# Two-layer diffusion trunk on one core: two modulation units of the second layer move into the probabilities' memory, and the sample's router logits move behind the prompt's output projection

**Profile.** One profiled execution on the slowest core, in us unless ns is written; L12 is line 12 of the kernel. 1 busy time (PEld: TensorE's weight loads), 2 busy tenths in 40 slices (PEclk: granted clock), 3 DMA queues, 4 the chain that ended last, 5 costly groups with the idle time before them and its releaser, 6 DMA issues.

```text
span 1273.4 us, 13823 instructions
## 1 busy us (share of the span) xinstructions
PE 1174.6 (92%) x5485; PEld 514.1 (40%) x5485; DVE 283.2 (22%) x681; ACT 187.6 (15%) x441; POOL 56.4 (4%) x68
## 2 busy tenths in 40 slices
PE   4999999999888989899989999999998989888998
PEld 2445463343333434243334454643433434343333
DVE  1156441201020210101233443312020110102013
ACT  1234221100000101001022341210000101000010
POOL 0513000000000000000011100000000000000000
PEclk9999999999999999999999999899999999999999
DMA  9959999999999999999993679789999999999996
GB/s 376 340 207 353 419 419 427 428 415 431 426 429 429 428 428 429 429 428 428 416 393 85 262 263 424 305 366 421 376 428 428 428 429 428 429 429 429 428 429 256
DMA packets 58495, 494.07 MB, mean 388 GB/s; under 512 B 5314, under 2 KB 6482, under 8 KB 27732
## 3 DMA queue, kind: packets, MB, share of 16 engines
q1 hardware_dynamic: 55408, 485.85, 91.9%
q0 software_dynamic: 2864, 7.46, 1.8%
q10 hardware_dynamic: 180, 0.17, 0.0%
HBM read 490.69 MB, written 3.16 MB: 388 GB/s over the span
## 4 chain that ended last, share of the span: by engine, by line
PE 65%; DMA 25%; issue 3%; DVE 2%; POOL 2%; ACT 2%; SPq 1%; POOLq 0%; DVEq 0%
PE bank L1050 40%; DMA ring<-in_w_gate 10%; PE bank L825 9%; DMA ring<-in_w_up 9%; PE bank L835 3%; PE bank L1020 3%; PE bank L1011 3%; DMA ring<-in_w_in_ab 2%; PE bank L794 2%; DMA ring<-in_w_down 2%; PE bank L772 2%; DMA ring<-in_w_mod 1%; DMA gbuf<-gate_rows 1%; PE bank L1100 1%; POOL hss L672 1%
## 5 line engine op out<-in xcount | busy, mean ns | idle before, releaser
L1050 PE MATMUL bank<-ring,hT 128*64 128x512 f32 x2816 | 638.9, 609 | 63.8 <-issue 29.2
L1050 PEld LDWEIGHTS bank<-ring,hT 128*64 128x64 f32 x2816 | 213.9, 140 | 464.3 <-issue 462.5
L825 PE MATMUL bank<-ring,hT 128*128 128x512 f32 (+1 forms) x352 | 148.3, 580 | 3.9 <-DMA ring<-in_w_in_ab 2.4
L825 PEld LDWEIGHTS bank<-ring,hT 128*128 128x128 f32 x352 | 66.6, 192 | 79.6 <-issue 76.3
L1803 DVE TENSOR_TENSOR work<-work,bank 128x512 f32<-128x512 f32 x56 | 38.5, 688 | 188.6 <-PE bank L1020 188.4
L1796 DVE TENSOR_TENSOR work<-work,bank 128x512 f32<-128x512 f32 x32 | 22.0, 688 | 238.5 <-PE bank L1050 238.5
L1837 DVE COPY work<-bank 128x512 f32<-128x512 f32 x16 | 11.1, 691 | 228.9 <-PE bank L1050 212.4
L1011 PE MATMUL bank<-work 128*128 128x128 f32 x512 | 60.4, 277 | 0.0
L1011 PEld LDWEIGHTS bank<-work 128*128 128x128 f32 x512 | 59.3, 194 | 0.0
L835 PE MATMUL bank<-ring,work 128*128 128x512 f32 x128 | 56.5, 595 | 0.7 <-DVE work L1624 0.7
L1354 ACT ACTIVATE hT<-bank 128x512 f32<-128x512 f32 x32 | 19.0, 595 | 250.3 <-PE bank L1100 250.3
(11 more groups left out here) (211 smaller groups left out, 668.0 us busy)
## 6 DMA issues: line engine op xcount, KB each, us to landing
ring<-in_w_gate SPq DMA_DIRECT2D x64, 2048.0 KB, 17.2
ring<-in_w_up SPq DMA_DIRECT2D x56, 2048.0 KB, 17.2
ring<-in_w_down SPq DMA_DIRECT2D x56, 2048.0 KB, 16.9
ring<-in_w_mod SPq DMA_DIRECT2D x23, 2048.0 KB, 12.5
work<-in_w_up SPq DMA_DIRECT2D x8, 2048.0 KB, 20.9
ring<-in_w_in_c SPq DMA_DIRECT2D x6, 2048.0 KB, 21.1
ring<-in_w_in_ab SPq DMA_DIRECT2D x4, 2048.0 KB, 21.5
ring<-in_w_down SPq DMA_DIRECT2D x8, 1024.0 KB, 16.8
```

The costliest lines, as they stand in the source:

```text
L825: ins = pe.matmul(b[:, 0:n], hT[:, c, t * P:(t + 1) * P], w[:, c, 0:n], start=c == 0, stop=c == DC - 1)
L1050: ins = pe.matmul(bank[banks[j]][64 * e:64 * e + 64, :], lhs[:, 4 * h + c, 64 * e:64 * e + 64], weights(e, c, j), start=(h, c) == (0, 0), ...
```

**Starting point.**

| what | value |
|---|---|
| median of 3 runs | 1276.59 us (1275.26 to 1279.63) |
| span of the profiled execution | 1273.4 us |
| PE busy | 1174.6 us, 92% |
| DVE, ACT, POOL busy | 283.2, 187.6, 56.4 us |
| DMA | 494.07 MB, mean 388 GB/s |
| chain that ended last | PE 65%, DMA 25%, issue 3% |
| second layer's dense stage | about 645 to 824 us of the span |

**Reference program.**

```python
# shift, scale, gate for attention; shift, scale, gate for the experts: 6 x 1024 columns
sh, sc, g, shf, scf, gf = split(silu(c) @ w_mod[l] + b_mod[l], 6)    # for prompt and sample
h = rmsnorm(x) * norm_mix * (1 + sc) + sh
q, k, v = split(h @ w_in_c, 3)                                       # 1024 x 3072
o = attention(rmsnorm(q), rmsnorm(k), v)     # sample: cached keys and a masked neighbourhood bias
x = x + g * (o @ w_out_c)                                            # 1024 x 1024
n = rmsnorm(x) * norm_ffn * (1 + scf) + shf
scores = softmax(n @ w_router)               # top 2 in the best group of 4 become the gates
x = x + gf * sum_e gate_e * ((silu(n @ w_gate[e]) * (n @ w_up[e])) @ w_down[e])
```

**Patch.** In the second layer, units 2 and 3 of modulation group 1 no longer go through the ring: they are loaded one after the other into the memory that later holds the attention probabilities, and are used between the input projections of the sample. The units of group 2 move to earlier places, the group 1 transpose ("modT", 1) moves from turn 4 to turn 1, a prompt projection moves from turn 1 to turn 2, and four instead of two of the first expert units are loaded ahead of the other early expert loads. At the end of the stage the sample's logits and token rows move from before the prompt's second output projection to behind it; the sample's logits are copied from the bank into `lg1`. In the first layer only the table changes, since "hk" is now listed by itself.

```diff
         7: [("hT", 1, 1), ("wo", 0, 0), ("rt", 1), ("hk", 1), ("wo", 1, 0), ("rc",), ("xT",), ("mod", 1, 0, 2),   # layer 0
...
     1: {"front": [("mod", 1, 1, 1), ("in", 0, 1), ("hT", 0, 0), ("in", 1, 1), ("in", 2, 1), ("in", 3, 1)],
-        "head": [("in", 4, 1), ("in", 5, 1)],
+        "head": [("in", 4, 1), ("mod", 1, 1, 2), ("in", 5, 1), ("mod", 1, 1, 3)],
         "keys": [("in", 0, 0), ("in", 1, 0)],
-        "scores": [("in", 2, 0), ("in", 3, 0)],
+        "scores": [("mod", 1, 2, 0), ("in", 2, 0), ("mod", 1, 2, 1), ("in", 3, 0)],
         0: [("in", 4, 0)],
-        1: [("T", 0), ("in", 5, 0)],
-        2: [("mod", 1, 1, 2)],
-        3: [("mod", 1, 1, 3)],
-        4: [("modT", 1), ("mod", 1, 2, 0), ("mod", 1, 2, 1), ("wo", 0, 1)],
-        5: [("mod", 1, 2, 2), ("wo", 1, 1)],
-        (6,): [("mod", 1, 2, 3)],
-        (7,): [("modT", 2)],
-        7: [("hT", 1, 1), ("wo", 0, 0), ("rt", 1), ("wo", 1, 0), ("rc",), ("xT",),
-            ("rt", 0), ("hT", 1, 0), ("hk", 0), ("pos",)]}}
+        1: [("T", 0), ("modT", 1), ("mod", 1, 2, 2)],
+        2: [("in", 5, 0)],
+        3: [("mod", 1, 2, 3)],
+        4: [("wo", 0, 1)],
+        5: [("wo", 1, 1)],
+        (6,): [("modT", 2)],
+        7: [("hT", 1, 1), ("wo", 0, 0), ("wo", 1, 0), ("rt", 1), ("xT",), ("rc",),
+            ("rt", 0), ("hT", 1, 0), ("hk", 1), ("hk", 0), ("pos",)]}}
...
-    return shifts[0:1] + inputs[0:1] + shifts[1:2] + inputs[1:] + shifts[2:4] + scales[0:2] + out + scales[2:4]
+    return shifts[0:1] + inputs[0:1] + shifts[1:2] + inputs[1:5] + shifts[2:3] + inputs[5:] + shifts[3:4] + scales + out
+APART = [("mod", 1, 1, 2), ("mod", 1, 1, 3)]
...
+        in_probs = work[:, 11264:15360].rearrange("p (r n) -> p r n", r=2)
...
-                free = 2 * l
+                free = 4 * l
...
+                    if u == APART[0]:
+                        sp.wait_ge(filled, fill(("hT", 1, 0, 0, 1)))
+                    else:
+                        sp.wait_ge(mod_used, mods_used[APART[0]])
+                    src = a["w_mod"][l].rearrange("(p r) n -> p r n", r=8)[:, 2 * k:2 * k + 2, GC * group:GC * (group + 1)]
+                    sp.dma_start(in_probs, src).then_inc(probs_unit_loaded, 16)
...
-                    pool.wait_ge(filled, fill(("S", 1) + turn(1, BATCHES - 1) + (1,)))
+                    pool.wait_ge(max_ready, TURNS + BATCHES)
...
+                if (l, j) == (1, 0):
+                    act.wait_ge(mod_used, mods_used[APART[-1]])
...
                 modulate(l, 1, 1)          # ScalarE
-                router(l, 1)
-                token_rows(l, 1)
+                if l == 0:
+                    router(l, 1)
+                    token_rows(l, 1)
                 norm(l, 1, 0)
                 rows_transposed(l)
+                if l == 1:
+                    router(l, 1)
                 router(l, 0)
                 modulate(l, 1, 0)
                 if l == 0:
                     mod(1, 0)
+                else:
+                    token_rows(l, 1)
                 token_rows(l, 0)
```

More of the change, by code:

```diff
@@ L154, in banks_of @@
         return [("hk", l, rest[0], h) for h in range(2)]
-    if kind == "rt":
-        return [("rt", l, rest[0])] + (banks_of(l, ("hk", 1)) if rest[0] else [])
     return [(kind, l) + rest]
@@ L164, in dense_units, with ring_units @@
         return [("mod", 0, 0, k) for k in range(4)] + inputs + shifts + scales + out + [("mod", 1, 0, k) for k in range(4)]
-    return shifts[0:1] + inputs[0:1] + shifts[1:2] + inputs[1:] + shifts[2:4] + scales[0:2] + out + scales[2:4]
+    return shifts[0:1] + inputs[0:1] + shifts[1:2] + inputs[1:5] + shifts[2:3] + inputs[5:] + shifts[3:4] + scales + out
+APART = [("mod", 1, 1, 2), ("mod", 1, 1, 3)]
+def ring_units(l):
+    return [u for u in dense_units(l) if u not in APART]
 def points(l):
@@ L231, in engine @@
         if kind == "rt":
-            return ("dve", "act")[name[2]]
+            return ("dve", "act")[name[2]] if name[1] == 0 else "dve"
         if kind == "qkv":
@@ L274, in build @@
         lg = sb("lg", [P, NE])
+        lg1 = sb("lg1", [P, NE])
         ss = sb("ss", [P, 8])
@@ L368, in build @@
         ld_bias = sem("ld_bias")
+        probs_unit_loaded = sem("probs_unit_loaded")
         turns = sem("turns")
@@ L385, in build @@
         max_ready, shared, o_ready = (sem(n) for n in ("max_ready", "probs_shared", "o_ready"))
-        prompt_scored = sem("prompt_scored")
+        prompt_scored, sample_scored = sem("prompt_scored"), sem("sample_scored")
         router_scaled = sem("router_scaled")
@@ L423, in build @@
                 k += 1
-        units = dense_units(0) + dense_units(1)
-        N0 = len(dense_units(0))
+        units = ring_units(0) + ring_units(1)
+        N0 = len(ring_units(0))
         mods_used = {u: i + 1 for i, u in enumerate(u for l in range(LAYERS) for u in released(l) if u[0] == "mod")}
         unit_no = {u: i for i, u in enumerate(units)}
-        free_order = [released(l) for l in range(LAYERS)]
+        free_order = [[u for u in released(l) if u not in APART] for l in range(LAYERS)]
         place, MOE_RING = {}, []
@@ L432, in build @@
             first = list(range(SLOTS)) if l == 0 else [MOE_RING[0][(i - OUTSIDE) % SLOTS] for i in range(SLOTS)]
-            mine = dense_units(l)
+            mine = ring_units(l)
             assert sorted(mine) == sorted(free_order[l])
@@ L645, in _ @@
             more = experts(0)
-            for g in range(N0, len(units)):
+            for u in dense_units(1):
+                if u in APART:
+                    l, group, k = u[1:]
+                    if u == APART[0]:
[4 more added lines that the diff above has]
+                    sp.dma_start(in_probs, src).then_inc(probs_unit_loaded, 16)
+                    continue
+                g = unit_no[u]
                 if g < N0 + SLOTS:
@@ L777, in mod @@
                 halves = (l, group, k) == (0, 0, 3)
-                w = rows2[3 if halves else arrived(("mod", l, group, k))]
+                if ("mod", l, group, k) in APART:
+                    pe.wait_ge(probs_unit_loaded, 16 * (APART.index(("mod", l, group, k)) + 1))
+                    w = in_probs
+                else:
+                    w = rows2[3 if halves else arrived(("mod", l, group, k))]
                 if k == 0 and 3 * l + group:
@@ L934, in logits @@
                 ins.then_inc(filled, 1)
-                if t == 1:
-                    token_rows(l, 1)
             def token_rows(l, t):
@@ L1236, in router @@
                 act.wait_ge(logit_max, TT * l + 2 - t)
-                ins = act.activation(sco[:, t, :], bank_of(("rt", l, 1))[:, 0:NE] if t else lg[:, :], ACT.Exp, bias=st2[:, t:t + 1],
+                logits = bank_of(("rt", 0, 1))[:, 0:NE] if (l, t) == (0, 1) else (lg, lg1)[t][:, :]
+                ins = act.activation(sco[:, t, :], logits, ACT.Exp, bias=st2[:, t:t + 1],
                                      accum_out=st2[:, 2 + t:3 + t])
-                ins.then_inc(emptied["act"] if t else prompt_scored, 1)
+                ins.then_inc(emptied["act"] if (l, t) == (0, 1) else (prompt_scored, sample_scored)[t], 1)
             def token_rows(l, t):
@@ L1494, in prompt_rows, with shift_row @@
             def prompt_rows(l):
+                name = ("xT", l, 1)
+                dve.wait_ge(filled, fill(name))
+                dve.tensor_copy(hT[:, 4:8, 0:P], bank_of(name)[:, :].rearrange("p (c q) -> p c q", c=4)).then_inc(emptied["dve"], 1)
+            def shift_row(l):
                 name = ("rc", l)
@@ L1498, in prompt_rows @@
                 dve.tensor_copy(rc[:, :], bank_of(name)[:, 0:NE]).then_inc(emptied["dve"], 1)
-                name = ("xT", l, 1)
-                dve.wait_ge(filled, fill(name))
-                dve.tensor_copy(hT[:, 4:8, 0:P], bank_of(name)[:, :].rearrange("p (c q) -> p c q", c=4)).then_inc(emptied["dve"], 1)
             def largest_logit(l, t):
@@ L1511, in largest_logit @@
                     dve.wait_ge(*emptied_by(name))
-                then(dve.tensor_reduce(st2[:, t:t + 1], bank_of(name)[:, 0:NE] if t else lg[:, :], AX.X, ALU.max))
+                elif l == 1:
+                    dve.tensor_copy(lg1[:, :], bank_of(name)[:, 0:NE]).then_inc(emptied["dve"], 1)
+                    dve.wait_ge(*emptied_by(name))
+                logits = bank_of(name)[:, 0:NE] if (l, t) == (0, 1) else (lg, lg1)[t][:, :]
+                then(dve.tensor_reduce(st2[:, t:t + 1], logits, AX.X, ALU.max))
                 dve.tensor_scalar(st2[:, t:t + 1], st2[:, t:t + 1], -1.0, None, ALU.mult).then_inc(logit_max, 1)
@@ L1702, in router @@
                 per_token = lambda v: v.unsqueeze(2).to_broadcast([P, TT, NE])
-                dve.wait_ge(*emptied_by(("rt", l, 1)))
+                dve.wait_ge(*((sample_scored, 1) if l else emptied_by(("rt", 0, 1))))
                 dve.wait_ge(prompt_scored, l + 1)
@@ L1899, in _ @@
                 out_project(l, 0, 0)
-                largest_logit(l, 1)
```

(13 more changed lines are left out.)

**After the run.** Change in run time: +0.47%.

The kernel after takes 1285.05 us in the median, the one before 1279.53 us in the same comparison. Each median is over 15 executions. The ratio is 1.0047, with a 95% interval of 1.0036 to 1.0058: slower by about 6.0 us (5.5 us between the medians), where 3 us less had been forecast. The measured time lies above the stated range. One execution of the kernel after took 1518.26 us, at a mean granted clock of 0.75 where the others had 0.97, and is left out of the ratio.

A forecast was written before the change was run, and what follows sets the result against it. The prediction took TensorE's dense work to set the start of the experts, which then stream the same bytes. It summed 1.5 + 1.8 - 0.3 = 3 us and predicted 1273.3 us, range 1267.5 to 1278.5.

The forecast's parts named there:

- The step that failed: Second layer's attention turns: the gate row's spread, 10.46 us, holds VectorE until 777.5 us; made three turns earlier, ready in time.
- The second term that failed: Attention turns: 1.5 us back from TensorE's waits, 1.5 us for ScalarE's copies of the probabilities and 0.7 us for VectorE.
- The third term, the end of the stage: End of dense stage: sample's logits and token rows leave the path, so the prompt's logits start about 1.8 us earlier.
- Its reading that TensorE is busy 15.00 us in each 15 us: Dense stage: TensorE's work sets the experts' start; that work is moved, not removed, so only its waits can go.
- the second unit in the probabilities' memory: Modulation unit that can load only when the first was read: a cost of about 0.3 us.
- the loads in the idle DMA stretch at 685 us: New loads from 685 to 700 us: the ring is full when the experts start, so earlier filling does not end the kernel earlier.

**Why the prediction was wrong.**

The main cause of the 6.0 us is the gate row of the second layer, which came 10.6 us later than before the change (788.1 for 777.5 us) although it was computed 7.3 us earlier (752.5 for 759.8 us). (The attention part itself began 2.9 us later in this trace.) With its write put ahead of the two stores of new keys and values on GpSimd's queue, and nothing else changed, the kernel took 1.0001 of the one before (0.9985 to 1.0017) instead of 1.0047. The rest of the change comes out at about nothing: 2.6 to 2.9 us lost in the attention turns against 1.8 us gained at the end of the stage.

- The step that failed: the prediction took it that a row made earlier is also spread earlier ("made three turns earlier it should be ready in time"), and so gave the spread no chance to come later. From the ready row to the use of the spread row it had been 17.7 us (759.8 to 777.5 us), and it became 35.6 us. Of the 17.9 us more, 12.5 us lie between the ready row and its issue (752.5 to 765.3 us, where it had been 0.3 us): GpSimd's program has the two stores ahead of it, which wait for the last prompt projection, and the diff moved that projection one turn back. The write itself took 8 us more (13.92 for 5.88 us), and the spread 2.7 us less (7.76 for 10.46 us). The diff showed the first half; the prediction did not follow what GpSimd's program does ahead of the row.

- The slower write is where the expert units come in. The change loads four of them ahead instead of two, which the prediction counted as neither gain nor loss, since the ring is full in time either way. That held for the expert stage (449.9 and 450.8 us from its first product to the end). But the units were under way together with the 1 MB of stores, which landed 10.3 and 14.6 us after issue, and the 4 KB row behind them with the second one. With two units ahead, as before, the stores landed in 4.3 and 5.5 us, the row in 4.1 us, and the ratio was 1.0001 too. With the units kept and the row sent ahead of the stores, the stores took 11.9 and 15.7 us and did no harm. So either half alone cost nothing here, and the two together make the row late; with two units ahead the row issued at 771.5 us still lands, about 4.4 us later, just before the 777.0 us at which the sample's output projection wants it. The Trainium skill, "DMA: Bandwidth & Descriptors", section "Issuing engines are not separate DMA queues", says that transfers started by SyncE, ScalarE or GpSimd run on the same 16 DMA engines and interleave; the trace agrees, by the stores' 14.6 us beside the expert units and 5.5 us without.

- What a late row costs: VectorE multiplies by it before it makes the shares of the probabilities of the next prompt turn. In the kernel before TensorE already waited 0.27 us for those shares, so the row had no slack, and here TensorE stood for 5.0 us, and the work behind the wait ran at the lower of the clock's two levels, 1.2 GHz. The windows of the kernel after, 785 to 800 us (busy us of PE, PEld, DVE, ACT, POOL; granted clock; DMA):

```profile
785.00:790.00 5.00, 0.61 (x2) 0.00 (x0) 1.84 (x5) 0.00 (x0) 0.00 (x0) 0.79 1.07 380
790.00:795.00 5.00, 3.42 (x18) 2.72 (x19) 4.43 (x17) 3.03 (x11) 0.29 (x1) 0.50 0.96 386
795.00:800.00 5.00, 4.22 (x21) 3.16 (x20) 2.85 (x9) 1.84 (x5) 0.28 (x1) 0.50 0.47 154
```

  TensorE is busy for only 0.61 us of the first 5 us, and the clock is 0.50 in the next ten. Between the sample's second input projection and the prompt's first output projection this makes 141.2 us instead of the 134.8 and 135.1 us of the two kernels in which the row came in time: 6.1 to 6.4 us. Holding the row back in the kernel before, with nothing else changed, cost as much and more: VectorE had it 7.4 us later, TensorE waited 7.4 us longer, and the ratio was 1.0078 (1.0049 to 1.0106). The Trainium skill, "TensorE: Matmul & The Clock Gate", section "Part 1: The HAM clock gate", says that the throttled state is the default and activity releases it; the trace agrees, with a clock of 0.50 behind the idle stretch and 1.00 ahead of it.

- The second term that failed: 1.5 us that the attention turns were to give back. Even with the row in time the stretch up to the prompt's first output projection is 2.6 to 2.9 us longer than before the change, not shorter, and the waits for ScalarE's copies of the probabilities, which were to shrink from 1.5 us, grew to 2.1 us. TensorE's timeline with two expert units ahead shows waits of 0.30, 0.71, 0.78 and 0.79 us in the last turns, where the kernel before had 0.27, 0.47, 0.19 and 0.66 us, with a modulation unit between the first two; the clock between 790 and 795 us was 0.66 for 1.00:

```profile
787.13 0.66 PE L941 MATMUL bank<-work 128*64 128x128 f32 x8 [0.30 <-ACT work L1332]
788.49 0.66 PE L790 MATMUL bank<-const,work 128*128 128x128 f32 x4 [0.71 <-DVE work L1650]
789.92 0.66 PE L941 MATMUL bank<-work 128*64 128x128 f32 x8 [0.78 <-ACT work L1332]
791.37 1.97 PE L790 MATMUL bank<-const,tmp 128*128 128x128 f32 x8 [0.79 <-DVE tmp L1510]
```

  Here ScalarE and VectorE, with the softmax and the last norm, set the pace, and work taken from between their steps is not saved but only done elsewhere. A wait of 1.5 us in turn 1 stayed too: 1.52 us ahead of the projection that stood there, 1.58 us ahead of the transpose that stands there now. The end of the stage pays as well. Where only that end was changed it takes 32.37 us; with the units moved and the row in time it takes 34.2 us, as the prompt's output projection there takes 14.7 to 14.8 us for 13.97 us and the prompt's logits 3.57 us for 2.41 us. Together the moved work costs 4.5 to 4.8 us by these stretches. The medians agree in sign and roughly in size: 1278.14 and 1278.48 us with the moved units and the row in time, 1274.86 us without the moved units and with the new end (22 executions against 12, difference of the means 3.1 us, 95% interval 1.5 to 4.6 by resampling).

- The third term, the end of the stage, was right in direction, and its size agrees by luck. The prediction gave 1.8 us, and the stretch from the prompt's first output projection to the first expert product went from 36.07 to 34.24 us, 1.83 us less. But this part of the change alone took it to 32.37 us, 3.70 us less (ratio 0.9983, 0.9967 to 0.9999), twice the term. The prompt's logits then start 2.0 us earlier, close to the 1.8 us of the prediction, and the work behind them takes 1.7 us less, which it had not counted. Its reading that TensorE is busy 15.00 us in each 15 us holds for the two windows that it quotes; the window of the kernel before in which the prompt's logits lie had gaps and a clock of 0.68 (columns as above):

```profile
805.00:820.00 15.00, 12.34 (x73) 11.46 (x73) 10.01 (x48) 5.59 (x15) 0.56 (x1) 0.68 0.98 371
```

  In the kernel after about half of the 3.70 us is lost again. The prompt's output projection begins at a lower clock (0.50 up to 800 us, 0.85 in the next five) and takes 15.01 us where it takes 13.97 us with the new end alone, and the prompt's logits take 3.58 us for 2.41 us, at a clock of 0.50 between 820 and 825 us.

- What held: the second unit in the probabilities' memory cost 0.4 us where 0.3 us had been set, and the expert stage behind its first product did not get shorter by the loads in the idle DMA stretch at 685 us (449.9 and 450.8 us). The terms of the sum give 3 us, which from 1276.59 us is 1273.6 us; the forecast of 1273.3 us is 0.3 us lower, and no reason stands for that.

- Left open: in the profiled executions of the three kernels with the moved units TensorE starts the second layer's first modulation unit at 645.7 to 646.6 us and takes 3.64 us for it and 8.2 us for the next projection; in the three without, it starts at 642.9 to 644.7 us and takes 2.4 to 2.8 us and 7.1 us. The table does not touch that point. The three profiled executions with the moved units all lie above the medians of their kernels and the other three below theirs, so this may be the spread between executions of one kernel; it was not tried.

**What to carry to other kernels.**

When a result is made earlier, follow the program of the engine that sends it on: a transfer leaves only when everything ahead of it in that program has been issued, and what stands there may wait for the very work that the same change moves back. A small transfer that others wait for goes ahead of bulk stores on its queue, and its landing time is not a constant: here it was 4 to 6 us with nothing ahead of it or with stores that had the DMA engines to themselves, and 13.7 us behind stores that shared them with weight loads. And ask of work that fills the waits of a chain what will fill them once it has moved: here a place with idle DMA looked better, and the move cost some 3 us even with the row in time.

**What the runs showed of the hardware.**

A 4 KB write landed about together with the 1 MB issued just ahead of it on GpSimd's queue, 13.7 us after issue with expert units under way and 4.1 us without; with nothing just ahead of it the same write took 5.5 us although the DMA engines were busy all the time (435 GB/s between 759 and 768 us). Neither the stores ahead of it nor the busy engines made it slow by themselves; the two together did.
